# Weight loads that wait for the transposes issued ahead of them

## The chip, the cores and the metric

The kernel runs as one program on the 8 cores of one Trainium2 chip, cores 0 to 3 on one die and 4 to 7 on the other. The cores don't talk to each other. The metric is the device time of the slowest core in microseconds. Each core has TensorE (PE), VectorE (DVE), ScalarE (ACT), GpSimd (POOL) and SyncE (SP), which work in parallel and wait for each other through semaphores, and 16 DMA engines that they share. A DMA is issued by an engine's own program, here by POOL (with a cast from f32 to bf16) or by SP, and lands later.

## The reference, cut to what matters

One step of a four-layer streaming encoder over 2 prompts of 4096 frames and 8 samples of 16 frames, width 2048.

```
for l in range(4):
    mk, mv = rms_norm(mem) @ w_mem_kv
    z = rms_norm(x) @ w_in                      # 4864 columns
    a_val, a_glu, a_gate, q, k, v, b_gate, cq, c_gate = split(z)
    u   = a_val * sigmoid(a_glu)
    y_a = (swish(layer_norm(causal_dwconv31(u))) @ w_pw + b_pw) * silu(a_gate)
    y_b = window_attention(q, k, v, bias, sinks) * silu(b_gate)   # chunks c-2..c of 64 frames
    y_c = softmax(cq @ mk.T) @ mv * silu(c_gate)                  # 256 memory tokens
    x   = x + concat(y_a, y_b, y_c) @ w_out
y = rms_norm(x)
```

## The kernel before, in words

**Tiling.** Each core takes a quarter of one prompt (1024 frames and the 512 ahead of it, of which 128 fewer are needed with each layer) and one sample. Activations lie with features on the 128 partitions and frames along the row. A product of the projections is a *unit*, 128 output columns of a weight: `("in", l, m)` for m = 0 to 37, `("mkv", l, k)`, and `("wo", l, m)`. A unit is worked in two to seven tiles of frames of up to 512, each 16 matmuls deep, written by line 1454 (in), 1469 and 1473 (mkv), and 1631 to 1635 (wo). In the order of a layer come keys, values and queries (m 12 to 21), the memory units with the memory queries (m 30 to 33), the convolution inputs (m 4 to 7 in turn with 0 to 3), the gates of the convolution and of the memory part (8 to 11, 34 to 37), the gates of the window attention (22 to 29), then wo.

**Weights.** A unit's weight, 128x2048, is one DMA of POOL (line 1173), into one of six slots `ring`. The load of unit n is issued once the last product of unit n-6 is done; `w_land` tells PE that it is there. POOL also builds the Toeplitz matrices of the convolution (`CT`, line 1211), halves of its squares (`Sa`, line 1259), and issues a few other loads, all in one order.

**Side work.** Between the products of the units PE works the attention. A chunk c of 64 frames has the step `S` (scores in four groups, lines 1514 to 1520), then DVE adds bias and takes the maximum, ACT takes the exponential (line 1730), DVE divides (line 2023), SP issues `T`, a DMA transpose of the probabilities of the chunk from `P` to `PT` (tile hx, lines 1312 and 1314), and PE's `AV` (1541 to 1543) multiplies with the values. `P` and `PT` have two buffers each. The memory attention does the same for tiles t of 128 frames: `MS` (1557), `MT` (tile zb, line 1323), `MA` (1569). The letter s in place of c or t stands for the sample. The convolution runs beside them: `CV` (1581), `Sp` (1593, column sums of its output and of the squares), then a layer norm (`LS`, `LR`, `LT`) and `PW` (1606), which the first wo product needs.

**What sets the order.** `chart()` lists every step with an engine, an estimated duration, a rank and the steps it depends on. `Chart.run()` plays the list in estimated time and writes down, for each engine, the order in which the steps begin. The program is then emitted in these orders, and no engine reorders anything on the chip. The planner assumes a transpose of a chunk to land some 6 us after its issue (`moves=(2.9, 2.4)` behind a step of 0.5), and puts `AV` at least 8 us behind it (`LATE_T`).

Of the kernel before, what the change touches and what calls it, by code (L numbers as in the profile page):

```python
# [315 lines left out]


BANKS_HELD = {"main": 5, "score": 3, "conv": 2, "side": 2}
REACH = {PE: 0.23, ACT: 0.14, DVE: 0.16, POOL: 0.16}
LATE = 2.0  # L320
LATE_DMA = 4.0
# [3 lines left out]
class Chart:  # L325


    def __init__(self):
        self.steps = {}

    def add(self, eng, ev, took, rank, after=(), bank=None, frees=None, th=None, th_free=None, moves=None):
        self.steps[eng, ev] = (took, rank, [a for a in after if a is not None], bank, frees, th, th_free, moves)

    def run(self):
# [20 lines left out]
        used = [0] * 8  # L355
        bank_of = {}
        th_n, th_done, th_of = 0, {}, {}
        pipe = 0.0
        n_left = len(steps)

# [8 lines left out]
        while n_left:  # L369
            best = None  # L370
            for e, keys in waiting.items():
                pick = None
                for key in keys:
                    st = steps[key]
                    s = max(free[e], ready[key])
                    if pick is not None and s > pick[0] + 1e-9 and s > free[e] + 1e-9:
                        continue
                    if st[3]:
                        s = bank_time(st[3], s)
                    if st[5] and th_n >= 2:  # L380
                        s = max(s, th_done.get(th_n - 2, 1e9))
                    cand = (s, st[1], key)
                    if pick is None or (max(s, free[e]) < pick[0] - 1e-9) or (s <= pick[0] + 1e-9 and st[1] < pick[1]):
                        pick = cand
                if pick and (best is None or pick[0] < best[0]):
                    best = pick
# [20 lines left out]
            if moves:  # L407
# [2 lines left out]
                pipe = begin + size  # L410
                end = pipe + fixed * 0.4 + 0.3
            ended[key] = end
            if frees:
                banks[holds[frees]][1] = end + 0.15
            if th_free:
# [422 lines left out]
def item_no(l, c):  # L838
    return ITEM_NO[l, c]
# [80 lines left out]
def build_body(nc, es):  # L920
# [235 lines left out]
    with nc.Block() as block:  # L1156

        @block.gpsimd
        def _(g):
            e = Seen(g)  # L1160
            for ev in order[POOL]:
                kind = ev[0]
                if kind == "w":
# [4 lines left out]
                    elif 1 < n < NSLOT:  # L1168
                        e.wait_ge(x_land[n - 1], 16)
                    elif n >= NSLOT:  # L1170
                        full(e, bank_name(last_quarter(final[units[n - NSLOT]])))
                    src = w_in_d[l, m] if u == "in" else w_mkv_d[l, m] if u == "mkv" else w_out_d[l, m]
                    g.dma_start(out=ring[n % NSLOT][:], in_=src).then_inc(w_land[n % NSLOT], 16)  # L1173
                elif kind == "ca":
# [970 lines left out]
```

## Time and profile before

| | |
|---|---|
| runs, median (lowest, highest) | 2340.44 us (2334.72, 2559.51), 3 runs |
| profiled execution, its own time | 2341.75 us |
| its span (slowest core, 7) | 2340.1 us |
| spans of the 8 cores | 2291.2 to 2340.1 us |
| PE busy | 2206.1 us, 94% of the span |
| DVE, ACT, POOL busy | 1349.7, 986.8, 396.8 us |
| DMA moved | 325.42 MB, 139 GB/s mean |

The profile is of one execution, on core 7. PE is busy in nearly the whole span, so a microsecond counts only if PE stands idle in it, or works at a lower clock. The time beyond PE's busy time, 134 us, is the sum of its gaps. How long a DMA takes is told from its issue to its landing.

### The profile page before, as it was taken

The numbers are of one execution on the slowest core, as the hardware profiler recorded it, in microseconds if no ns is written. First come the engines' busy times: TensorE is split into PE (matmuls) and PEld (weight loads), VectorE is DVE, ScalarE is ACT, GpSimd is POOL, SyncE is SP. The second block draws the span as 40 slices with busy tenths as digits, with TensorE's granted clock in tenths as the row PEclk, the third lists the DMA queues.
The fourth block names the chain that finished last, engine by engine and source line by source line (L and its number), as shares of the span: only waits on it lengthen the run. The fifth ranks groups of instructions, "written<-read, shape, count | busy, mean of one in ns | idle before, by whom it ended". The sixth has DMA issues, their size and how long they took to land.

```text
span 2340.1 us, 46725 instructions; the slowest of 8 cores (2291.2 to 2340.1 us)
## 1 busy us (share of the span) xinstructions
PE 2206.1 (94%) x15004; PEld 1293.6 (55%) x15004; DVE 1349.7 (58%) x4027; ACT 986.8 (42%) x2889; POOL 396.8 (17%) x486
## 2 busy tenths in 40 slices
PE   5899999899999999888999999899999999988996
PEld 4655555444545665544555566555555576655664
DVE  5625898833363368766344536678634525887445
ACT  4325556513341355544234235455334234554333
POOL 0110242000002104300000210341000221420003
PEclk9999999999999999989999999999999999999998
DMA  9577778737865778695587688978387598974665
GB/s 242 127 122 118 132 132 138 92 68 177 203 166 114 124 127 144 109 106 94 103 200 189 141 133 144 103 132 148 81 191 218 130 164 126 141 124 104 135 153 169
DMA packets 346286, 325.42 MB, mean 139 GB/s; under 512 B 234368, under 2 KB 294208, under 8 KB 343488
## 3 DMA queue, kind: packets, MB, share of 16 engines
q0 software_dynamic: 42080, 141.63, 38.6%
q1 hardware_dynamic: 303968, 180.82, 34.9%
q8 instruction: 125, 2.05, 0.4%
q14 instruction: 113, 0.93, 0.2%
HBM read 356.11 MB, written 61.81 MB: 179 GB/s over the span
## 4 chain that ended last, share of the span: by engine, by line
PE 68%; DVE 12%; DMA 8%; issue 6%; ACT 4%; SPq 1%; DVEq 0%; POOL 0%; ACTq 0%; POOLq 0%
PE ps L1454 39%; PE ps L1632 10%; PE ps L1635 10%; DMA cd<-cst 3%; DMA hx<-hx 2%; DMA za<-cd 2%; DVE hx L1860 2%; DVE hx L2023 2%; PE ps L1473 1%; PE ps L1469 1%; PE ps L1606 1%; PE ps L1581 1%; SPq L1314 1%; DVE za L2100 1%; DVE hx L2139 1%
## 5 line engine op out<-in xcount | busy, mean ns | idle before, releaser
L1454 PE MATMUL ps<-hx,ring 128*128 128x512 bf16 (+11 forms) x7536 | 1371.6, 337 | 18.1 <-DVE hx L1860 10.8
L1454 PEld LDWEIGHTS ps<-hx,ring 128*128 128x128 bf16 x7536 | 711.4, 99 | 548.4 <-issue 49.3
L1730 ACT ACTIVATE hx<-ps,negm 128x192 bf16<-128x192 f32 x608 | 249.5, 428 | 137.7 <-DVE negm L1999 102.0
L1632 PE MATMUL ps<-gy,ring 128*128 128x448 bf16 (+4 forms) x1536 | 306.5, 334 | 0.0
L1635 PE MATMUL ps<-gy,ring 128*128 128x448 bf16 (+6 forms) x1536 | 298.9, 337 | 0.0
L1999 DVE CUSTOM_DVE_ANT_0 ps<-ps,biasP_s,der 128x192 f32<-128x192 f32 x608 | 221.2, 421 | 73.1 <-PE ps L1518 57.9
L1173 POOL DMA_DIRECT2D ring<-w_in_r x152 | 83.3, 548 | 983.7 <-PE ps L1454 771.2
L1632 PEld LDWEIGHTS ps<-gy,ring 128*128 128x128 bf16 x1536 | 147.8, 97 | 118.1 <-issue 0.7
L1635 PEld LDWEIGHTS ps<-gy,ring 128*128 128x128 bf16 x1536 | 147.6, 98 | 117.0 <-issue 2.6
L1802 ACT ACTIVATE hx<-za,par 128x448 bf16<-128x448 f32 (+4 forms) x144 | 94.1, 654 | 268.9 <-DVE za L2122 268.9
L2131 DVE TENSOR_TENSOR za<-za 128x448 f32<-128x448 f32 (+6 forms) x180 | 106.6, 592 | 170.6 <-ACT za L1813 168.5
L1707 ACT ACTIVATE th<-ps 128x512 f32<-128x512 f32 (+6 forms) x192 | 98.2, 513 | 239.1 <-PE ps L1454 173.1
L2122 DVE TENSOR_TENSOR za<-ps,za 128x512 f32<-128x512 f32 (+6 forms) x192 | 112.0, 584 | 116.4 <-PE ps L1632 116.3
L1211 POOL TENSOR_TENSOR za<-maskJ_s,wc 128x1280 bf16<-128x1280 bf16 x64 | 150.2, 2347 | 60.1 <-PE ps L1581 51.0
L1923 DVE SCALAR_TENSOR_TENSOR gt<-th,ps 128x448 bf16<-128x448 f32 (+6 forms) x144 | 83.5, 580 | 124.1 <-ACT th L1707 123.3
L2023 DVE TENSOR_SCALAR hx<-hx,rec 128x192 bf16<-128x192 bf16 (+1 forms) x616 | 141.1, 303 | 8.9 <-DVE rec L2017 0.5
L1691 ACT ACTIVATE gy<-ps 128x448 bf16<-128x448 f32 (+6 forms) x105 | 50.3, 479 | 223.0 <-PE ps L1454 222.7
L1730 ACT ACTIVATION_READ_ACCUMULATOR hx<-ps,negm 128x1 f32 x608 | 129.3, 213 | 0.0
L1173 POOL DMA_DIRECT2D ring<-w_out_r x64 | 33.8, 528 | 468.6 <-PE ps L1632 317.8
L1759 ACT ACTIVATE zb<-ps,mneg 128x256 bf16<-128x256 f32 (+1 forms) x168 | 77.8, 474 | 46.8 <-DVE mneg L2032 45.8
L1813 ACT ACTIVATE za<-za 128x448 f32<-128x448 f32 (+6 forms) x180 | 95.2, 529 | 4.8 <-DVE za L2131 4.8
L1514 PE MATMUL ps<-hx,gy 128*128 128x192 bf16 x304 | 68.4, 247 | 22.0 <-ACT hx L1730 9.4
(176 smaller groups left out, 2332.0 us busy)
## 6 DMA issues: line engine op xcount, KB each, us to landing
ring<-w_in_r POOLq DMA_DIRECT2D x152, 512.0 KB, 7.3
ring<-w_out_r POOLq DMA_DIRECT2D x64, 512.0 KB, 7.0
ring<-w_mkv_r POOLq DMA_DIRECT2D x32, 512.0 KB, 8.9
xscr<-za SPq DMA_DIRECT2D x48, 256.0 KB, 3.3
xscr<-za SPq DMA_DIRECT2D x48, 232.0 KB, 7.0
za<-xb SPq DMA_DIRECT2D x8, 1024.0 KB, 12.7
za<-xscr SPq DMA_DIRECT2D x32, 256.0 KB, 6.1
za<-xscr SPq DMA_DIRECT2D x32, 232.0 KB, 6.2
```

The source lines that it names most:

```text
L1173: g.dma_start(out=ring[n % NSLOT][:], in_=src).then_inc(w_land[n % NSLOT], 16)
L1211: g.tensor_tensor(out=toe[gp % 2], in0=maskJ[:].rearrange("p (j h) -> p j h", j=16).unsqueeze(1).to_broadcast([128, 10, 16, 8]), in1=w.uns ...
L1454: mm_ = pe.matmul(ps[:, 0:n], lhsT=wt[:, 128 * k:128 * k + 128], rhs=hT[:, k, t0:t0 + n], start=k == 0, stop=k == KC - 1)
L1632: mm_ = pe.matmul(ps[:, 0:nm], lhsT=w, rhs=y, start=False, stop=q == 3 and k == 3)
L1635: mm_ = pe.matmul(ps[:, 0:n], lhsT=w, rhs=y, start=q == 0 and k == 0, stop=False)
L1707: ac.activation(out=t[:, 0:n], in_=ps[:, 0:n], func=AF.Tanh, scale=0.5).then_inc(th_set, 1)
L1730: x = ac.activation(out=P[b][:, o:o + 192], in_=ps[:, 192 * kv:192 + 192 * kv], func=AF.Exp, bias=negm[b][:, q:q + 1], scale=-1.0, accum_o ...
L1813: ac.activation(out=sqt[r % 2][:, 0:n], in_=x[:, 0:n], func=AF.Square).then_inc(xo_sq, 1)
L1999: x = dv.tensor_tensor_reduce(out=sc, in0=sc, in1=b, scale=-1.0, scalar=der[l % 2][:, o + q:o + q + 1], op0=ALU.add, op1=ALU.min, accum_ou ...
L2023: x = dv.tensor_scalar(out=p, in0=p, scalar1=rec[a % 2][:, q:q + 1], scalar2=None, op0=ALU.mult)
L2122: dv.tensor_tensor(out=x[:, 0:n], in0=ps[:, 0:n], in1=x[:, 0:n], op=ALU.add).then_inc(ps_done(ev), 1)
L2131: dv.tensor_tensor(out=acc[:, a0:a0 + n], in0=acc[:, a0:a0 + n], in1=sqt[r % 2][:, 0:n], op=ALU.add).then_inc(acc_add, 1)
```

## The change

Two things are tied to one another. In the planner, a weight load (a step whose name begins with `w`) is not begun before the end of every transpose (`T` or `MT`) that has been begun so far in the plan (`turned`). A transpose would also have to keep a distance to the last weight load, but with `APART = -99.0` that rule never holds anything. For each load the planner notes in `turns` the last `T` and the last `MT` ahead of it. In the program, POOL then waits for the landing of these two ahead of the load (`pt_land`, `pmt_land`), in addition to the wait for the slot.

```diff
+APART = -99.0
...
         self.steps = {}
+        self.turns = {}
...
+        turned, weight, last_turn = 0.0, -9.0, {"T": None, "MT": None}
...
                     s = max(free[e], ready[key])
+                    if key[1][0] == "w":
+                        s = max(s, turned)
+                    elif key[1][0] in last_turn:
+                        s = max(s, weight + APART)
...
             ended[key] = end
+            if key[1][0] in last_turn:
+                turned, last_turn[key[1][0]] = max(turned, end), key[1]
+            elif key[1][0] == "w":
+                weight = s
+                self.turns[key[1]] = [ev for ev in last_turn.values() if ev]
...
                         full(e, bank_name(last_quarter(final[units[n - NSLOT]])))
+                    for t in c.turns[ev]:
+                        if t[0] == "T":
+                            a = item_no(*t[1:])
+                            e.wait_ge(pt_land[a % 2], 16 * (a // 2 + 1))
+                        else:
+                            a = mem_no(*t[1:])
+                            e.wait_ge(pmt_land[a % 2], 16 * (a // 2 + 1))
                     src = w_in_d[l, m] if u == "in" else w_mkv_d[l, m] if u == "mkv" else w_out_d[l, m]
```

The number of loads, transposes and products stays. Because the planner plays the list with the new rule, the orders of all five engines change in every layer. The first place is POOL's order in layer 3, at the weights of the units (in, 3, 7) and after. Here is what stood there: TENSOR_TENSOR is `CT`, CAST is `Sa`, the DMAs are weight loads, and in brackets stands what each waits for.

```order
L1211 TENSOR_TENSOR za<-maskJ_s,wc 128x1280 [waits ps_full6]
L1173 DMA ring2<-w_in_r 128x2048 [waits ps_full4]
L1259 CAST za<-cst0 128x268 [waits sq_read,ps_free6]
L1211 TENSOR_TENSOR za<-maskJ_s,wc 128x1280 [waits ps_full1]
L1173 DMA ring3<-w_in_r 128x2048 [waits ps_full3]
L1259 CAST za<-cst1 128x268 [waits sq_read,ps_free1]
L1211 TENSOR_TENSOR za<-maskJ_s,wc 128x1280 [waits ps_full4]
L1224 TENSOR_SCALAR u32<-u32 128x46 [waits ps_free3]
L1259 CAST za<-cst0 128x268 [waits sq_read,ps_free4]
L1211 TENSOR_TENSOR za<-maskJ_s,wc 128x1280 [waits ps_full1]
L1259 CAST za<-cst1 128x268 [waits sq_read,ps_free1]
L1211 TENSOR_TENSOR za<-maskJ_s,wc 128x1280 [waits ps_full4]
```

And here is what stands there now, around the same `CT` steps.

```order
L1230 TENSOR_TENSOR za<-maskJ_s,wc 128x1280 [waits ps_full4]
L1278 CAST za<-cst1 128x268 [waits sq_read,ps_free4]
L1230 TENSOR_TENSOR za<-maskJ_s,wc 128x1280 [waits ps_full6]
L1192 DMA ring4<-w_in_r 128x2048 [waits pt_land0,pmt_land0]
L1192 DMA ring5<-w_in_r 128x2048 [waits ps_full7]
L1192 DMA ring0<-w_in_r 128x2048
L1192 DMA ring1<-w_in_r 128x2048 [waits ps_full7]
L1192 DMA ring2<-w_in_r 128x2048
L1192 DMA ring3<-w_in_r 128x2048 [waits ps_full7]
L1278 CAST za<-cst0 128x268 [waits sq_read,ps_free6]
L1230 TENSOR_TENSOR za<-maskJ_s,wc 128x1280 [waits ps_full1]
L1278 CAST za<-cst1 128x268 [waits sq_read,ps_free1]
```

The load into slot 4 is that of (in, 3, 7). It waits for the landing of `T` of chunk 16 and `MT` of tile 8, and the five loads after it, which before were spread over the `CT` and `Sa` steps, follow at once.

The second place is PE's order in layer 3, from the scores `MS` of memory tile 8 (the first row, 128x256) to the first product with the weight of (in, 3, 7). Line 1473 is now what line 1454 was. The first part:

```order
L1576 MATMUL ps<-mkT,gy 128x256 x4
L1473 MATMUL ps<-hx,ring 128x208 x4
L1612 MATMUL ps<-za,onesblk_s 8x268 x2
L1473 MATMUL ps<-hx,ring 128x208 x12
L1600 MATMUL ps<-za 128x134 x10
L1473 MATMUL ps<-hx,ring 128x208 x4
L1560 MATMUL ps<-hx 128x512
L1561 MATMUL ps<-hx 128x512
L1562 MATMUL ps<-hx 128x512
L1612 MATMUL ps<-za,onesblk_s 8x268 x2
```

The second part follows directly on it. Its last row, 128x480, is that first product.

```order
L1506 MATMUL ps<-identb,hx 128x128 x4
L1600 MATMUL ps<-za 128x134 x10
L1612 MATMUL ps<-za,onesblk_s 8x268 x2
L1600 MATMUL ps<-za 128x134 x10
L1588 MATMUL ps<-zb,kvb 128x128 x8
L1600 MATMUL ps<-za 128x134 x10
L1560 MATMUL ps<-hx 128x512
L1561 MATMUL ps<-hx 128x512
L1562 MATMUL ps<-hx 128x512
L1612 MATMUL ps<-za,onesblk_s 8x268 x2
L1473 MATMUL ps<-hx,ring 128x480 x8
```

Before, `MS` of tile 8 came far behind (in, 3, 7), since the transposes of layer 3 were in the order T 8 to 17, MT s, T 18, MT 5 and on to MT 8 after T 22. Now they alternate, from T 13, MT 5 to T 19, MT 11. Of the 248 weight loads, 56 wait for a transpose that no load ahead of them has waited for, 16, 15, 14 and 11 of them in the layers 0 to 3.

## Rows read from the trace of the kernel before

**Rows 1.** Spans and granted TensorE clock of the cores: the least and the most.

```profile
core 5: 2291.2 us, clock 0.989
...
core 7: 2340.1 us, clock 0.981
```

**Rows 2.** Stages of core 7: start:end, length, busy us and count by engine, clock, DMA.

```profile
120.00:460.00 340.00, 323.82 (x2109) 177.54 (x2107) 236.95 (x825) 175.77 (x609) 66.54 (x73) 0.99 0.77 123
700.00:1080.00 380.00, 354.18 (x2339) 202.63 (x2340) 226.69 (x786) 166.74 (x586) 83.14 (x94) 0.96 0.79 121
1300.00:1620.00 320.00, 305.79 (x2218) 185.06 (x2217) 188.69 (x702) 143.94 (x526) 80.43 (x92) 0.98 0.83 132
1830.00:2180.00 350.00, 330.42 (x2518) 214.59 (x2516) 220.56 (x722) 159.45 (x534) 84.24 (x99) 0.98 0.78 131
```

**Rows 3.** Who PE waited for: us, times, longest. One of 32 rows, none names a weight load.

```profile
PE ps L1593 <- POOL za L1259: 12.1, 6, 9.0
```

**Rows 4.** Page, costliest groups: the weight loads on POOL.

```profile
L1173 POOL DMA_DIRECT2D ring<-w_in_r x152 | 83.3, 548 | 983.7 <-PE ps L1454 771.2
```

**Rows 5.** Tile ring: issue to landing of its loads.

```profile
DMA to landing us min/median/max: 4.9/7.3/39.6
```

**Rows 6.** Issue to landing of the transposes: line 1314, then line 1323.

```profile
DMA to landing us min/median/max: 3.7/5.7/41.5
...
DMA to landing us min/median/max: 3.0/4.3/19.6
```

**Rows 7.** DMA issues of 284 to 286 us: name, count, us to landing.

```profile
hx<-hx SPq DMA_TRANSPOSE x1, 4.0
```

**Rows 8.** The same of 1470.8 to 1474.5 us, after the first transpose there.

```profile
ring<-w_in_r POOLq DMA_DIRECT2D x1, 512.0 KB, 15.3
zb<-zb SPq DMA_TRANSPOSE x1, 18.6
```

**Rows 9.** The same of 1010 to 1020 us.

```profile
ring<-w_in_r POOLq DMA_DIRECT2D x1, 512.0 KB, 28.6
hx<-hx SPq DMA_TRANSPOSE x2, 37.3
```

**Rows 10.** Windows of core 7 in which PE stood, columns as in rows 2.

```profile
410.00:430.00 20.00, 12.50 (x73) 6.19 (x71) 12.22 (x42) 9.64 (x31) 0.53 (x1) 0.94 1.27 115
1030.00:1070.00 40.00, 24.38 (x117) 11.64 (x115) 22.44 (x66) 17.11 (x49) 1.59 (x3) 0.79 1.16 103
1510.00:1530.00 20.00, 11.02 (x60) 5.33 (x58) 7.88 (x26) 5.54 (x25) 4.76 (x4) 0.75 0.83 82
2090.00:2110.00 20.00, 14.75 (x96) 8.04 (x95) 16.60 (x64) 12.53 (x49) 2.74 (x5) 0.84 0.88 143
```

**Rows 11.** Layer 3, last score products of memory tile 4, and its transpose.

```profile
L1557 PE MATMUL ps<-mkT,gy x4: 273/273/273, 1958.4 to 1958.7; 128*128 128x256 bf16 x4
...
1967.09 1.22 SPq L1323 DMA_TRANSPOSE zb<-zb  x1
...
zb<-zb SPq DMA_TRANSPOSE x1, 5.6
```

**Rows 12.** The same of memory tile 5.

```profile
L1557 PE MATMUL ps<-mkT,gy x4: 272/272/283, 2033.1 to 2034.6; 128*128 128x256 bf16 x4
...
2044.85 5.95 SPq L1323 DMA_TRANSPOSE zb<-zb  x1
...
zb<-zb SPq DMA_TRANSPOSE x1, 8.9
```

**Rows 13.** Layer 2, memory tile 9, the same three rows.

```profile
L1557 PE MATMUL ps<-mkT,gy x4: 272/272/273, 1536.8 to 1537.9; 128*128 128x256 bf16 x4
...
1544.60 4.12 SPq L1323 DMA_TRANSPOSE zb<-zb  x1
...
zb<-zb SPq DMA_TRANSPOSE x1, 9.7
```

**Rows 14.** Chain that ended last: start us, us, what.

```profile
139.17 1.79 PE ps L1473 x32
```

## The prediction

> **What bounds the kernel now.** I read the cores first [rows 1]: the slowest, core 7, takes 2340.1 us and core 5 takes 2291.2, with the same program. So some 49 us of the time are not work but stalls that one core has and another has less of. Then I read the stages [rows 2]: PE is busy 323.8 of 340 us in layer 0's projections, 354.2 of 380 in layer 1's, 305.8 of 320 in layer 2's and 330.4 of 350 in layer 3's. The gaps are 16.2, 25.8, 14.2 and 19.6 us, 75.8 in all, and they lie where the attention is worked beside the projections. PE is the bound, and what it waits for there decides the result.
>
> The weights are not among it. No row of PE's waits names a DMA into ring [rows 3]. POOL issues each load when the slot is free, and stands idle 983.7 us ahead of the loads of w_in, mostly for PE [rows 4]. A load lands 7.3 us after its issue in the median [rows 5], and its slot was freed five units earlier, 20 to 60 us of PE's work. The transposes matter more. Those of the chunks land after 3.7 us at least, 5.7 in the median and 41.5 at most, those of the memory part after 3.0, 4.3 and 19.6 [rows 6]. One that stands alone takes 4.0 [rows 7]. A load and a memory transpose issued in the same 4 us take 15.3 and 18.6 [rows 8]. Around 1010 us two transposes take 37.3 in the median beside a load that takes 28.6 [rows 9], and just after it PE is busy for only 24.4 of 40 us, with the clock at 0.79 in the mean [rows 10].
>
> **The change, part by part.** Nothing is removed or added on PE, DVE and ACT: the same products, in another order. Added are waits on POOL, ahead of 56 loads of the 248, and the order that the planner makes of them. A wait that POOL passes costs well below a microsecond in a load that takes 0.548 us to issue [rows 4], so the waits by themselves are nothing, hidden under POOL's idle time. If that cover were gone, they would cost at most 56 x 0.5 = 28 us of POOL, and PE only what of it reaches the convolution (below).
>
> *Loads that come too late.* The rule holds back a load until the transposes ahead of it have landed, and a transpose that begins meanwhile holds it back again. The planner therefore collects loads and issues them late. A load is on time only if PE has enough work between the last scores of the transpose that it waits for and its first use. That work I count in columns of the new order, at the rate of one row: 32 products of 128 columns in 1.79 us [rows 14], 0.437 ns a column. What is needed is (a) from the end of the scores to the landing of the transpose, and (b) the load. For (a) the rows give, in layer 3, from 1958.7 + 0.3 to 1967.1 + 5.6, or 13.7 us [rows 11], and from 2034.6 + 0.3 to 2044.85 + 8.9, or 18.9 us [rows 12]; in layer 2 from 1538.2 to 1544.6 + 9.7, or 16.1 [rows 13]. I take 16.2, near the middle one. For (b) I take 0.5 + 7.3 [rows 4, 5]. Together 24.0 us. Five loads have clearly less (two more lack under 1 us and are left out):
>
> - layer 2, unit (in, 1): 47616 columns, 20.8 us, from the scores of memory tile 3. Late by 3.2.
> - layer 2, unit (in, 2): 36088 columns, 15.8 us, from memory tile 5. Late by 8.2.
> - layer 3, unit (in, 4): 48640 columns, 21.3 us, from chunk 10. Late by 2.7.
> - layer 3, unit (in, 0): 34336 columns, 15.0 us, from chunk 11. Late by 9.0, of which the 2.7 have passed already: 6.3.
> - layer 3, unit (in, 7): 16272 columns, 7.1 us, from memory tile 8. Late by 16.9.
>
> That is 37.3 us. Layers 0 and 1 have at least 27.7 us at each load, and lose nothing at this price. With the cheapest ends, 13.7 for (a) and 0.5 + 4.9 for (b) [rows 5, 11], it is 19.1 us in place of 24.0, and the sum is 3.3 + 4.1 + 12.0 = 19.4. With a transpose as slow as in rows 8, some 7 us from the scores and 18.6, and (b) as before, it is 33.4, and the three large ones alone are 17.6 + 18.4 + 26.3 = 62.3.
>
> *What queues behind the waiting load on POOL.* The `CT` and `Sa` steps of the convolution stand behind it, and `CV` and `Sp` on PE wait for them. PE waits 12.1 us for `Sa` now [rows 3]. Doubled is the upper end, nothing the lower; I take half, 6 us, as the largest stall, at (in, 7), covers its own `CT` and `Sa` steps.
>
> *The layer norm and `PW` before wo.* The last of `PW` now stands just behind the first wo product of layer 3 in PE's order, but 78 us of PE's work lie ahead of it, more than the convolution's end needed before. I take nothing; without this cover every microsecond of it would be PE's.
>
> *The clock.* Where PE stands long it drops: 0.79 over the 40 us of the longest stall, 1.00 in none of the windows with a stall [rows 10]. For one stall of 17 us I add 4 us, up to 8 if there are two.
>
> *What is relieved.* A load no longer starts while a transpose is in flight, so the slowest transposes should become faster. The four stalls of rows 10 hold 7.5, 15.6, 9.0 and 5.3 us of gap, 37.4 together, and they all lie near slow transposes. All of it is the upper end, none the lower. I take 60%, 22 us, as the loads that wait are then issued in a row, up to six of them, and the transposes behind such a row still meet them.
>
> For that the Trainium skill has a rule: in "DMA: Bandwidth & Descriptors", section "SWDGE vs HWDGE vs iDMA", the DMAs of GpSimd and those of SP feed different queues of each DMA engine, and it serves them in turn. By it a transpose beside a load would take at most about twice its 4.0 us, the relief would only be the step from 8 to 4, hidden behind the 8 us that the plan leaves, and the sum would be +47. The trace disagrees on the size, with 18.6 us [rows 8].
>
> The sum: 37.3 + 6 + 4 - 22 = 25.3 us. On the profiled execution's 2341.75 us it makes 2367.0. The median of the runs shown lies 1.3 below that execution, so I forecast 2366 us.
>
> **The rivals.**
>
> *The relief wins.* Loads and transposes apart, all 37.4 us of stalls go, and the late loads cost the cheapest end: -37.4 + 19.4 = -18.0, some 2322 us. For it speaks that the slowest core has the most of such stalls [rows 1, 10], and that every transpose lands faster, which shortens (a) too. Against it speaks that the new order puts the memory transposes of layer 3 close together, and (in, 7) is short of time at every price that the rows show. It decides if (a) falls below 13.7 us.
>
> *Nothing moves.* If the transposes have landed before the slot is free, the wait is met and only the order is new; the large stalls stay. Then the time is 2340. For it: most of the loads have 40 us and more of slack. Against it: five don't.
>
> *Starvation with slow transposes.* Loads in a row of up to six put 0.5 MB each in front of the next transposes, and (a) takes what rows 8 show. Then 62.3 + 12 for POOL + 8 for the clock, and 10 relieved: +72, or 2412 us. It decides from 33 us between scores and landed load. Against it: most transposes of the two layers land within 10 us.
>
> The same page, section "Rules for kernel authors", says to issue a DMA early and wait for it late, and that a transpose next to ordinary DMAs needs nothing. By it the change pays the late loads and gets nothing back: 37.3 + 6 + 4, or 2388 us. It lies between my forecast and the third rival, and its chance is in theirs. On the second half of it the trace disagrees [rows 7, 8].
>
> **How the numbers follow.** The forecast has a chance of 0.52, with its own range from 2340 to 2392. The relief has 0.18, nothing 0.10, slow transposes 0.20. The range is 2317 to 2412: below it lies a quarter of the relief's case, and above it half of the third rival's, some 0.15 to 0.2 in all. A change of 2% is 47 us, about what a measurement of this kernel can tell from none, so the bounds are 2294 and 2387. Faster than that needs all that divides core 7 from core 5: 0.04. Slower: 0.17 of the slow transposes and 0.09 of the forecast's upper part, 0.26. Within: 0.70.
>
> **What would show it.** PE's waits of the changed kernel should name a DMA into ring (or POOL's late issue of it) at the units (in, 2) of layer 2 and (in, 0), (in, 7) of layer 3, with 6 to 17 us each; the window of layer 3's projections should grow by 20 to 30 us, and those of layers 0 and 1 shrink, with fewer transposes above 15 us. The median landing of the transposes should fall from 5.7 towards 4. I'd be wrong if no such wait is there (then the slack was larger than the columns say), if layers 0 and 1 grow as well (then POOL's convolution steps are what waits), or if the transposes stay as slow (then the loads were not what slowed them).

## The result: a little faster, and where the time went

The change takes 2331.11 us (median of 21 runs), the kernel before took 2356.78 beside it (21 runs). The ratio is 0.9954, with a 95% interval from 0.9933 to 0.9975. So the change gains 0.46%, some 11 us, where I had forecast a loss of 25.3. The medians differ by more than the ratio, since in some executions some cores run at a lower clock from no stall of their own, and the ratio leaves most of these out; for means of my own further down I take *quiet* executions alone, those that the ratio keeps and in which no core's granted clock is below 0.979.

The first view is the cores of the profiled execution: the least, the slowest, and the one that was slowest before.

```profile
core 1: 2303.6 us, clock 0.987
core 2: 2332.4 us, clock 0.983
...
core 7: 2305.9 us, clock 0.986
```

Before, the cores lay between 2291.2 and 2340.1 us [rows 1]. Now they lie between 2303.6 and 2332.4. The spread fell from 49 to 29 us, and the mean over the eight cores did not fall at all: it was 2313.3 and is 2315.1. These are single executions, and 49 us was a wide one: over quiet executions slowest less fastest core is 34 to 39 us in the mean for the kernel before, on four chips, and 24.0 and 20.1 us for the change, on two. The metric is the slowest core, so the gain lies in the tail. This is the main reading, and the experiments below bear it out.

Was the rule at work? Here is what POOL's loads of weights waited for, on core 2: us in total, times, longest.

```profile
POOL ring L1192 <- DMA hx<-hx: 237.1, 27, 16.8
POOL ring L1192 <- DMA zb<-zb: 34.4, 9, 9.2
```

Loads stood 271.5 us for transposes in all, 36 times. The change does what it says. Now the landings of the transposes, first those of the chunks (line 1333), then those of the memory part (line 1342).

```profile
DMA to landing us min/median/max: 3.6/4.6/24.2
...
DMA to landing us min/median/max: 3.0/3.6/12.6
```

The medians fell from 5.7 to 4.6 and from 4.3 to 3.6, the longest from 41.5 to 24.2 and from 19.6 to 12.6 [rows 6]. Summed over the eight cores' traces and divided by eight, the landings of over 15 us fell from 3.6 to 1.6 a core for the chunks, and from 1.8 to none for the memory part. The traces also show which meetings the rule ends. Loads issued while a transpose is in flight fell from 55 to 6 a core, of 248. Transposes issued while a load is in flight fell only from 72 to 55, of 122, as a transpose waits for no load.

What PE waited for on core 2, among it the two rows that the prediction priced:

```profile
PE ps L1625 <- DVE za L2119: 17.2, 11, 4.5
PE ps L1612 <- POOL za L1278: 14.6, 8, 6.3
...
PE ps L1473 <- DMA ring<-w_in_r: 9.4, 4, 6.1
```

The last row is new: PE does wait for weights, four times, 9.4 us in all. The prediction had 37.3 there. The row above it was 12.1 us on the slowest core before [rows 3]. Since cores differ, I added such lists over all eight cores and divided by eight (us per core):

| PE waits for | before | change |
|---|---|---|
| a weight load | 0.0 | 6.6 |
| POOL's `Sa` (second squares), for `Sp` | 7.0 | 15.7 |
| DVE's `LT`, for `PW` | 14.0 | 16.1 |
| ACT's exponential, for the scores of another chunk or a projection's product | 6.2 | 0.9 |
| DVE after a projection's product, for scores | 4.1 | 0.0 |
| a transpose, for `AV` | 2.8 | 0.0 |
| all waits of PE | 104.7 | 109.8 |

The waits for transposes and nearly all of those for the exponential are gone, and waits for POOL and for weights have come in their place. The fifth row is a matter of order: 3.3 us of it are there as well with small loads (e10 below), and the change has 3.2 us of another wait in its place, of scores for DVE at line 2072. The stages of core 2, columns as in [rows 2]:

```profile
120.00:460.00 340.00, 327.47 (x2119) 181.53 (x2142) 236.75 (x834) 171.80 (x613) 66.51 (x73) 0.99 0.72 124
700.00:1080.00 380.00, 370.05 (x2462) 214.82 (x2488) 247.58 (x835) 179.83 (x609) 81.46 (x95) 1.00 0.71 123
1300.00:1620.00 320.00, 311.13 (x2244) 190.20 (x2266) 203.35 (x731) 154.09 (x544) 77.10 (x92) 0.99 0.79 131
1830.00:2180.00 350.00, 319.43 (x2475) 212.47 (x2473) 193.88 (x703) 150.63 (x520) 78.50 (x95) 0.96 0.74 123
```

PE's gaps were 16.2, 25.8, 14.2 and 19.6 us on core 7. On core 2 they are 12.5, 10.0, 8.9 and 30.6. The first three windows have over 20 fewer matmul records than weight loads into PE, so their gaps are even a little smaller than that. Layers 0 to 2 became smoother and layer 3 became rougher.

What makes core 2 the slowest now? One more of its waits, and where the chain that ended last has it from:

```profile
PE ps L1533 <- DVE cst L2081: 10.5, 2, 9.9
```

```profile
2070.87 18.27 DMA cd<-cst
```

And the DMAs issued from 2060 to 2071 us:

```profile
ring<-w_in_r POOLq DMA_DIRECT2D x3, 512.0 KB, 9.7
zb<-w_pw_r POOLq DMA_DIRECT2D x1, 512.0 KB, 18.4
cd<-cst SPq DMA_DIRECT2D x1, 134.0 KB, 18.3
hx<-hx SPq DMA_TRANSPOSE x1, 24.2
```

Three held loads go out in a row at 2060.4 us. A chunk's transpose issued 1.8 us later takes 24.2, the longest of all. With it a store of the convolution's output (`cd<-cst`) takes 18.3 and holds up DVE, and DVE the scores, 9.9 us. The load of the `PW` weight beside them isn't held by the rule, which takes steps named exactly `w` and not, as I had written, all whose name begins with it. Cores 0, 2 and 6 have this wait at 6.0 to 9.9 us, the five others have none above 0.6. They are the three slowest cores. When the change ran again (e16), core 7 alone had it, 8.1 us behind a store of 15.8, and core 7 was the slowest. On all four the same three loads go out ahead, and the transpose behind them takes 20.6 to 24.9 us. So what is left of the tail in these two executions comes for a good part from one transpose behind a row of loads, which the rule doesn't prevent.

### The profile page after: what moved, and what is told of

Same layout as the page of the kernel before. It is cut to its first block, busy times and chain, and to the rows that moved or that the text cites. A ratio compares the mean times of both kernels' runs of the same rounds, so it can differ in the third digit from the quotient of the medians.

```text
span 2332.4 us, 46665 instructions; the slowest of 8 cores (2303.6 to 2332.4 us)
## 1 busy us (share of the span) xinstructions
PE 2190.0 (94%) x14880; PEld 1295.8 (56%) x15004; DVE 1344.9 (58%) x4027; ACT 986.7 (42%) x2889; POOL 391.9 (17%) x486
## 4 chain that ended last, share of the span: by engine, by line
PE 74%; DVE 10%; issue 6%; DMA 5%; ACT 3%; SPq 1%; DVEq 0%; POOL 0%; ACTq 0%; POOLq 0%
PE ps L1473 44%; PE ps L1651 10%; PE ps L1654 10%; DMA ring<-w_in_r 2%; DVE hx L1879 2%; PE ps L1600 1%; DMA gy<-xb 1%; PE ps L1492 1%; PE ps L1488 1%; DMA za<-cd 1%; DVE za L2119 1%; PE ps L1533 1%; PE ps L1625 1%; DVE hx L2158 1%; DVE hx L2042 1%
## 5 line engine op out<-in xcount | busy, mean ns | idle before, releaser
L1473 PE MATMUL ps<-hx,ring 128*128 128x464 bf16 (+11 forms) x7451 | 1357.6, 335 | 30.1 <-DVE hx L1879 10.6
L1654 PE MATMUL ps<-gy,ring 128*128 128x512 bf16 (+6 forms) x1497 | 290.7, 336 | 2.9 <-DVE gy L2133 0.9
L2042 DVE TENSOR_SCALAR hx<-hx,rec 128x192 bf16<-128x192 bf16 (+1 forms) x616 | 135.6, 293 | 9.5 <-DVE rec L2036 0.9
L2018 DVE DVE_READ_ACCUMULATOR2_ANT negm<- 128x1 f32 x616 | 85.6, 139 | 0.0
```

The lines of the kernel that those rows point to most:

```text
L1473: mm_ = pe.matmul(ps[:, 0:n], lhsT=wt[:, 128 * k:128 * k + 128], rhs=hT[:, k, t0:t0 + n], start=k == 0, stop=k == KC - 1)
L1654: mm_ = pe.matmul(ps[:, 0:n], lhsT=w, rhs=y, start=q == 0 and k == 0, stop=False)
L2018: x = dv.tensor_tensor_reduce(out=sc, in0=sc, in1=b, scale=-1.0, scalar=der[l % 2][:, o + q:o + q + 1], op0=ALU.add, op1=ALU.min, accum_ou ...
L2042: x = dv.tensor_scalar(out=p, in0=p, scalar1=rec[a % 2][:, q:q + 1], scalar2=None, op0=ALU.mult)
```

## The experiments

After the result I had four theories. **A**: the waits keep loads and transposes apart, and that is the gain. **B**: the new orders are the gain, whatever the waits do. **C**: the orders gain, and the late loads take part of it back. **D**: the gain comes from one place, layer 3. After the first four runs **E** was added: separation gains as long as it costs nothing, and the rest of the waiting loses part of it again.

Beside the ratio with its interval stand two means over quiet executions: the mean of the eight cores' spans, and the slowest core's span. The chips differ by some 0.5%, so each row has the kernel before on the same chip beside it. These means have a bias: a kernel's own long stalls lower the clock too, and such executions drop out. e1 has none left, with a lowest clock of 0.968 to 0.978 where its ratio was taken.

| kernel | ratio to before, 95% | mean of cores, slowest | before, same chip |
|---|---|---|---|
| the change | 0.9954 [0.9933, 0.9975] | 2314.9, 2327.7 | |
| e1 orders only | 1.0134 [1.0078, 1.0190] | none quiet | 2314.5, 2334.0 |
| e2 waits only | 1.0017 [0.9971, 1.0063] | 2330.0, 2340.1 | same |
| e3 layers 0, 1 | 0.9983 [0.9946, 1.0020] | 2313.7, 2329.8 | same |
| e4 layers 2, 3 | 0.9961 [0.9929, 0.9994] | 2315.4, 2333.3 | same |
| e5 before again | 1.0013 [0.9959, 1.0068] | 2320.4, 2335.9 | 2318.5, 2337.7 |
| e6 rule once | 0.9932 [0.9894, 0.9971] | 2319.2, 2330.1 | same |
| e7 12 us | 0.9850 [0.9805, 0.9895] | 2301.0, 2310.5 | same |
| e8 16 us | 0.9857 [0.9806, 0.9907] | 2303.1, 2311.8 | same |
| e9 12 us, order only | 0.9962 [0.9919, 1.0006] | 2298.3, 2311.1 | 2308.0, 2325.1 |
| e10 before, small loads | 0.9822 [0.9784, 0.9861] | 2280.3, 2284.7 | same |
| e11 8 us | 0.9991 [0.9957, 1.0024] | 2307.8, 2323.2 | same |
| e12 24 us | 0.9967 [0.9932, 1.0001] | 2301.4, 2312.4 | same |
| e13 change, small loads | 0.9885 [0.9798, 0.9971] | 2297.3, 2302.4 | 2311.1, 2329.9 |
| e14 12 us again | 0.9892 [0.9837, 0.9946] | 2292.8, 2304.1 | same |
| e15 12 us, order only again | 0.9928 [0.9891, 0.9965] | 2300.8, 2315.8 | same |
| e16 change again | 0.9969 [0.9939, 1.0000] | 2310.2, 2321.0 | same |

### Orders alone, waits alone (e1, e2)

e1 has the change's orders and no waits in the program. e2 has the orders of before and the waits, each for the last transposes that the old plan had begun.

```diff
# e1
-                    for t in c.turns[ev]:
+                    for t in []:
# e2
-                        s = max(s, turned)
+                        pass
```

> The orders of the change on all engines, without the waits of the loads on the transposes in the program: a load is issued as soon as its slot is free and POOL reaches it. Theory A (the waits keep loads and transposes apart, and that is the gain): the gain is lost, and the late loads of layers 2 and 3 too; many transposes above 10 us again, ratio to the kernel before 1.000 to 1.005. Theory B (the new orders are the gain, the waits do little): the ratio stays at 0.993 to 0.997, as with the change. Theory C (the gain is in the order, and the late loads cost 7 us of PE a core): better than the change, 0.990 to 0.993, and no PE wait on ring.

> The orders of the kernel before on all engines, with the waits alone: each load waits for the last T and MT begun ahead of it in the old plan. Theory A: most of the gain is here, ratio 0.993 to 0.998, transposes beside loads fall from 98 of 118 towards 70, and the spread between the cores narrows from 49 us to about 30. Theory B: nothing or slower, 1.000 to 1.005, since POOL's convolution steps stand behind the waits without the planner knowing. In layer 3 no load is as late as in the change, so PE waits on ring for under 3 us.

e1 is 1.3% slower than before. Its chunks' landings of over 15 us are 6.5 a core. Its slowest core, what PE waits for, and one row of what ACT waits for:

```profile
PE ps L1533 <- ACT hx L1749: 28.9, 4, 22.4
PE ps L1612 <- POOL za L1278: 27.2, 10, 15.7
```

```profile
ACT hx L1749 <- DMA hx<-hx: 64.7, 9, 26.4
```

Scores stand behind an exponential, 22.4 us at once, and the exponential for a transpose that has to free its buffer, up to 26.4. PE still waits 3.5 us a core for weights in e1, so about half of what late loads cost comes with the order and not with the waits; A and C had none. The orders alone are no gain: B and C fall, for the change. e2 makes no difference (1.0017). Its chunks' landings of over 15 us are 1.0 a core, but `Sa` stands behind the waits on POOL, in orders that knew nothing of them:

```profile
PE ps L1612 <- POOL za L1278: 38.1, 14, 5.8
```

Over all cores that wait is 34.5 us, against 7.0 before and 15.7 in the change. The waits make the transposes faster, and the planner, which knows of them, halves their price on POOL. Neither part gains alone. e2 also shows the two sides of the waits apart, by the table: the mean of the cores rose by 15.5 us, and the slowest core's distance to it fell from 19.5 to 10.1.

### The rule in two layers (e3, e4)

```diff
# e3 (e4 with >= 2)
-                    if key[1][0] == "w":
+                    if key[1][0] == "w" and key[1][1][1] < 2:
...
-                self.turns[key[1]] = [ev for ev in last_turn.values() if ev]
+                self.turns[key[1]] = [ev for ev in last_turn.values() if ev and key[1][1][1] < 2]
```

> The rule, its orders and waits in layers 0 and 1 alone. The stalls of PE near slow transposes of layer 1 go in the change (388 to 382 us from the end of mkv to the gates in the median core), and layers 2 and 3 gave nothing. Theory A: the whole gain is here and more, as the late loads of layers 2 and 3 are left out: 0.991 to 0.996. Theory D (the gain is in layer 3, whose stage is 10 us shorter but whose wo stage is 12 us longer): 0.998 to 1.001.

> The rule in layers 2 and 3 alone. Theory A: no gain, 1.000 to 1.004, since PE waits 7 us a core on loads and 3 to 12 us at PW in front of wo. Theory D: 0.995 to 0.998, the gain of the change. If the parts add up, the ratios of this run and of the one with layers 0 and 1 multiply to 0.9954.

0.9983 and 0.9961; their product is 0.9944, and the whole change has 0.9954. The parts add up within their intervals. Each ratio lies where D had it (0.998 to 1.001 and 0.995 to 0.998) and outside of what A had (0.991 to 0.996 and 1.000 to 1.004). The quiet means say the reverse: the slowest core gains 4.2 us with the rule in layers 0 and 1 and 0.7 with it in 2 and 3, where PE waits 5.6 us a core for weights. The two measures disagree, and differences of this size are within the scatter, so the pair doesn't decide where the gain is made, and D stands open.

### The comparison's own scatter (e5)

> The kernel before, unchanged, run a second time as if it were another kernel. It prices the comparison itself: a ratio within 0.997 to 1.003 of 1, with 1 in the interval, makes the change's 0.9954 [0.9933, 0.9975] more than the scatter of two equal kernels. Under every theory 1.000. If instead it comes out 0.4% or more from 1, the gain is not to be explained at all. The profiled cores of before span 49 us from the shortest to the longest and those of the change 29 us: if the spread is the kernel's own, this run shows 40 us or more again; if it is chance of one execution, it may show 30.

1.0013 [0.9959, 1.0068], so 1 is inside. In its three quiet executions slowest less fastest core is 32.8 us in the mean, and the slowest core lies 15.5 us above the mean of the cores, against 17 to 19.5 for before on the four chips and 11 to 13 for the change. The spread belongs to the kernel.

### The rule, once for each load (e6)

A load waits for the transposes that had begun when its slot came free, and not for later ones.

```diff
-                        s = max(s, turned)
+                        held.setdefault(key, (turned, list(last_turn.values())))
+                        s = max(s, held[key][0])
...
-                self.turns[key[1]] = [ev for ev in last_turn.values() if ev]
+                self.turns[key[1]] = [ev for ev in held[key][1] if ev]
```

> The change with one part taken back: a weight load waits for those probability transposes only that had been begun when its slot came free, not for those that come into the order while it is held back; in the planner and in the program alike. Late loads, the largest cost in the prediction (+37.3 us), can then hardly occur: TensorE's waits for a load should fall from 6.6 us per core to under 1. If those late loads cost the change the time by which TensorE waits for them, 0.28% is gained on it, so 0.9926 (2331 times 0.997) against before; if keeping every load apart from every transpose is what gains (theory A), the transposes' landings of over 10 us rise again from 7.1 a core towards 10.5 and the ratio goes back to 0.999.

PE's waits for weights fall to 0.6 us a core and those for `Sa` to 4.9. The chunks' landings of over 10 us rise from 7.1 to 9.5 a core. The ratio, 0.9932, is that expected if late loads cost what PE waits for them, but the interval also holds the change's 0.9954, and by the quiet executions it is 0.9967 (2330.1 by 2337.7). It doesn't decide. What it does show is that late loads can be had away without loss.

### Holding a load back for a bounded time (e7, e8, e11, e12)

The planner holds a load back for at most `HOLD` us, and the program waits only for transposes landed by then in the plan. The four kernels differ in the number.

```diff
+HOLD = 12.0
...
-                        s = max(s, turned)
+                        s = max(s, min(turned, held.setdefault(key, s) + HOLD))
...
+                landed[key[1][0]].append((end, key[1]))
...
-                self.turns[key[1]] = [ev for ev in last_turn.values() if ev]
+                self.turns[key[1]] = [[ev for t, ev in row if t <= s + 0.01][-1] for row in landed.values() if any(t <= s + 0.01 for t, _ in row)]
```

> A load is held back by the planner for 12 us at most, and waits in the program only for the transposes that the plan has landed by then. Between the change and before: most loads still go out into a gap between transposes, none late. Theory A (waits keep loads and transposes apart, and that is the gain): slow landings lie between, 8 to 9 of over 10 us a core, and the ratio lies at 0.996 to 0.999. Theory E (the gain is made by the separation that costs nothing, and the rest of the waiting loses it again through late loads and POOL's steps behind them): 0.990 to 0.994, TensorE's wait for the second scaling back from 15.7 us a core to 9 or less and its wait for a load from 6.6 to under 1.

> The same with 16 us. Theory A: a little nearer to the change than the kernel with 12 us, 0.995 to 0.998. Theory E: as with 12 us, 0.990 to 0.994. If the two kernels, which differ in nothing but this number and so in the orders that follow from it, lie more than 0.5% apart, then what decides is how the orders happen to fall out (theory B), not how far loads and transposes are kept apart.

> The bound at 8 us. Theory E (a hold that is shorter than a load's slack costs nothing, and each transpose let past is a gain): between before and the kernel with 12 us, and nearer to the latter: 0.985 to 0.991. Theory B (how the orders fall out): anywhere from 0.98 to 1.0.

> The bound at 24 us: between the kernels with 12 and 16 us (0.985 and 0.986) and the change, which has none (0.995). Theory E: late loads begin to come, TensorE waits 1 to 4 us a core for loads and some 8 to 12 us for the second scaling back; ratio 0.987 to 0.993. Theory B: anywhere from 0.98 to 1.0.

12 and 16 us beat both kernels: 0.985 and 0.986, and with 12 us on a second chip 0.989 (e14), where the change has 0.9969. By the quiet executions the kernel with 12 us is 0.9883 and 0.9889 of before on the two chips. PE hardly waits for weights there (0.2 us a core), and its waits for POOL's `Sa` are 7.6 us. The sum of all its waits is 92.9 us a core, against 104.7 before. Its slowest core:

```profile
PE ps L1614 <- POOL za L1280: 15.0, 8, 7.3
PE ps L1627 <- DVE za L2121: 14.6, 11, 4.5
```

24 us give 0.9967 (0.9945 by quiet executions), and PE waited 0.3 us a core for weights, so the late loads that I expected there did not come. What grew is the wait of `PW` for the layer norm (DVE's `LT`), 23.1 us a core against 15.7 with 12 us. 8 us give 0.9991. That is not the smooth curve of E, which had 0.985 to 0.991 for 8 us: the kernel with 8 us has few waits for `Sa` (2.1 us a core), but new ones at other steps, 4.5 for `VT` (the transposes of values ahead of the attention) behind ACT, and 3.5 for `CV` behind a DMA. Part of what the number does is how the orders fall out (B).

### The same orders without the waits (e9, e14, e15)

e9 and e15 are the kernel with 12 us without the loop over `c.turns` in the program, as in e1. e14 is e7 again, on one chip with e15 and e16.

> The kernel that holds a load back 12 us at most (0.985 against before), with its orders and without its waits in the program: each load goes out as soon as its slot is free and the steps ahead of it on POOL are done. Theory A/E (the program has to keep loads and transposes apart, as it did for the change, whose order alone was 1.3% slower than before): landings of over 15 us rise from 1.8 a core to 4 or more, and the ratio is 0.993 or more. Theory B (this order is the better one by itself): 0.983 to 0.988, with the landings up all the same.

> The bound at 12 us, again, beside its order alone and the change on one chip. 0.985 to 0.990 if its first figure holds; theory A/E: ahead of its order alone by 0.6% or more.

> The same orders without the waits. Theory A/E: 0.994 or more, with 6 or more of all transposes' landings above 10 us for each 5 of the kernel with waits, and a spread between cores of 40 us as in the run before. Theory B: within 0.3% of the kernel with waits.

Orders alone have 0.9962 and 0.9928, with waits 0.9850 and 0.9892. Against the expectation, landings of over 15 us hardly differ (1.5 and 1.9 a core without, 1.8 in both with). What differs is how many chunk transposes have a load issued while they are in flight: 23 a core without the waits and 9 with them. By the quiet means the order brings 0.6% (2315.8 by 2329.9) and the waits another 0.5% (2304.1 by 2315.8). The ratios of e14 and e15 have intervals that overlap, but the two kernels ran on one chip, and compared with each other they differ by 11.7 us, with a 95% interval of some 3 to 20 (5 and 11 executions). So here, unlike in the change, the order is a gain by itself, and the waits add about as much. How the waits do it isn't shown: the landings are alike, and PE's waits are 88.8 and 94.8 us a core in this pair, 92.9 and 91.2 in the one before. A/E and B each have half of the time, and A's mechanism isn't seen in its half.

### What contention costs, what the waiting costs (e10, e13, e16)

Loads after the first six move 128 of 2048 columns, so the layers use wrong weights; e10 has the orders and waits of before, e13 those of the change.

```diff
+                    part = slice(None) if n < NSLOT else slice(0, 128)
-                    g.dma_start(out=ring[n % NSLOT][:], in_=src).then_inc(w_land[n % NSLOT], 16)
+                    g.dma_start(out=ring[n % NSLOT][:, part], in_=src[:, part]).then_inc(w_land[n % NSLOT], 16)
```

> The kernel before, with weight loads that move a sixteenth of their bytes (128 of 2048 columns; the first six, one for each slot, whole), so that its layers work with wrong weights: orders and waits are those of before. It bounds what loads take from the transposes and all else: if the relief that the prediction put at 37.4 us in all is there, TensorE's waits that hang on transposes (second scaling of the gates, parallel write, scores for room) go, the sum of the landings of probability transposes falls from 545 us a core to 400 or less (107 at some 4.0), and the ratio is near 0.984. If slow transposes were mostly off the path, the ratio is 0.992 or more. 0.975 would say that loads also hold up what the prediction left out (state transposes, POOL's own loads).

> The change, orders and waits, with weight loads that move a sixteenth of their bytes, as in the kernel before with small loads (0.9822, its fast runs within 0.1 us of each other). Nothing is slow or late then, so what it is above 0.9822 is what orders and waits cost without contention. If the change's gain is contention taken away (1.8% to be had) less a cost of waiting, it is 0.985 to 0.991: with the change at 0.9954, 0.4 to 1.0% of contention is then left in it. If its orders are as good as those of before, 0.982 to 0.984 and the change has left 1.2% of contention. Under 0.980, its orders would be the better ones by themselves, against what its order alone showed (1.0134).

> The change itself, unchanged, beside them: 0.9954 as before, at most 0.3% off. The kernel with the 12 us bound should be ahead of it by 0.5 to 1.0%.

The cores of e10, the most and the least, then those of e13, the least and the most:

```profile
core 1: 2284.7 us, clock 0.989
...
core 5: 2274.5 us, clock 0.991
```

```profile
core 1: 2292.8 us, clock 0.989
...
core 6: 2302.6 us, clock 0.986
```

With small loads the cores lie within 10 us of each other in both kernels, and slowest less fastest core is 10.0 and 8.5 us in the mean of the quiet executions, against 34.3 and 36.1 for before beside them. **Most of the spread between cores is made by the big loads.** POOL still takes 548 ns to issue one, so it isn't the issuing. The transposes of the chunks in e10:

```profile
DMA to landing us min/median/max: 3.7/3.8/11.3
```

The longest is 11.3 us, and before it was 41.5 [rows 6]. Small loads relieve every other DMA too, not the transposes alone, so what follows is the price of contention with the weight loads as a whole. The two kernels differ in one wait above all; e10's slowest core has

```profile
PE ps L1594 <- POOL za L1260: 3.3, 4, 1.5
```

and e13's

```profile
PE ps L1613 <- POOL za L1279: 13.9, 8, 5.6
```

Over all cores that is 2.2 against 13.5 us. With this the change can be taken apart, by the quiet ratios of the slowest core and 2330 us:

- Contention, before: 1 - 0.9826 (2284.7 by 2325.1) = 1.74%, or 40.5 us.
- Orders and waits without contention: 0.9882 (2302.4 by 2329.9) - 0.9826 = 0.56%, or 13.0 us.
- Left in the change, late loads among it: 0.9962 (2321.0 by 2329.9) - 0.9882 = 0.80%, or 18.6 us.

40.5 - 18.6 = 21.9 us are taken away, 13.0 are paid, and 8.9 remain as gain, 0.38%. Some 6 of the 18.6 are waits for late loads (5.8 in e16, 6.6 in the change's own trace), so some 28 us of contention went and 6 came back in that form. The three terms are from two chips, each beside its own kernel before. e13's figure rests on two quiet executions and its interval is wide, so the two terms that need it are good to a few microseconds. The gain needs e16 and before alone, and is firmer: e16's interval reaches 1.0000, the first one's 0.9975.

The same table says where the gain lies. On e16's chip the mean of the cores went from 2311.1 to 2310.2, so the average core gets back just what it pays. The slowest core's distance to the mean fell from 18.8 to 10.8 us, and that is the gain. For e10 the mean fell by 27.7 us and the distance by 12.7 more: contention costs every core, and the slowest one most.

## Why the prediction was wrong, step by step

**The direction was wrong**: +25.3 us forecast, -11 measured, -8.9 by the account above. The rival that the relief wins had the sign, with 0.18. Its 2322 us was too much gain.

**Late loads, +37.3: mis-sized, 6.6 us a core (9.4 on the slowest).** The loads were indeed issued late and the places were right, the prices not. Unit (in, 7) of layer 3 came nearest. The chain that ended last on core 2, start and length:

```profile
1994.13 4.49 DMA zb<-zb
1998.66 0.47 issue
1999.15 10.25 DMA ring<-w_in_r
2009.39 0.24 issue
2009.63 3.36 PE ps L1473 x8
```

The scores of memory tile 8 ended at 1985.1. From there to the landed transpose 13.5 us passed and to the landed load 24.3; the prediction had 24.0. But PE on the same stretch:

```profile
1984.52 0.60 PE L1576 MATMUL ps<-mkT,gy 128*128 128x256 bf16 x4
...
2002.98 0.60 PE L1612 MATMUL ps<-za,onesblk_s 128*8 128x268 bf16 x2 [6.26 <-POOL za L1278]
2009.63 1.36 PE L1473 MATMUL ps<-hx,ring 128*128 128x480 bf16 x3 [6.05 <-DMA ring<-w_in_r]
```

I had given it 7.1 us of work by its columns. It was busy for 9.5 of the 18.2 us up to 2003.3, as short products take more than their columns (ten of 134 columns took 0.75 us here, and 0.59 by the rate used) and the granted clock was 0.82 there, and it stood 6.3 us for `Sa`. Only 6.1 remained for the load. Here is POOL:

```profile
1999.15 3.27 POOL L1192 DMA_DIRECT2D ring<-w_in_r  x6 [5.77 <-DMA zb<-zb]
2002.36 0.47 POOL L1278 CAST za<-cst 128x268 bf16<-128x268 f32 x1
```

`Sa` stands behind the waiting load and behind six issues of 3.27 us. So one late transpose holds PE up in two places one after the other, and the first hides much of the second. I had added them: 16.9 for the load, and 6 for POOL on top. Together they were 12.3.

The others nearly vanished. For (in, 0) of layer 3 I had 24.0 us from scores to landed load. The scores of chunk 11 ended at 1919.9, and its transpose and the load behind it went so:

```profile
1924.03 1.44 SPq L1333 DMA_TRANSPOSE hx<-hx  x1
```

```profile
hx<-hx SPq DMA_TRANSPOSE x1, 3.7
```

```profile
1928.23 0.53 POOL L1192 DMA_DIRECT2D ring<-w_in_r  x1 [9.56 <-DMA hx<-hx]
```

```profile
ring<-w_in_r POOLq DMA_DIRECT2D x1, 512.0 KB, 5.5
```

That is 13.8 us in all, and PE waited 0.8. The error has two parts. I priced (a) with three memory transposes of before [rows 11 to 13], also where the load waits for a chunk's. And I took rows in which a load was in flight beside the transpose, which is what the change does away with. The saving and the cost hung on one number, and I had used its old value for the cost. For (in, 2) of layer 2, the wait was 1.2 us, where the prediction had 8.2. There the whole way took 23.0 us, from 1436.4 to 1459.4, but PE stood 4.9 of it for `Sa`, and was busy for some 17.0, not 15.8.

**POOL's steps behind the waits, +6: too small.** Over the cores `Sa` costs 8.7 us more than before, 15.7 against 7.0, and 11.3 more where no contention blurs it (13.5 against 2.2). In e2 it was 27 more. That step deserved a large price: `CT` and `Sa` are short and needed at once, and each load's wait is theirs too.

**Layer norm and `PW`, 0: nearly right**, 2.1 us more. **The clock, +4**: it was 0.73 in the mean from 1985 to 2010 us, where PE worked only 10.3 us, and over the whole execution 0.983 on the slowest core, against 0.981. No cost shows in the whole.

**Relief, -22: mechanism right, size somewhat too small.** Taken away were some 28 us. The whole to be had was 40.5 us against the 37.4 that I had read off four windows [rows 10]. That they lie so near is partly luck, since e10 relieves every DMA in every layer and the windows are four stalls of one core. 28 of 40.5 is 69%, against the 60% taken. The reason given for taking less than all, slow transposes behind a row of loads, was right: the slowest cores of the change stand there.

**The page's rule.** I had weighed the Trainium skill, "DMA: Bandwidth & Descriptors", section "Rules for kernel authors", by which a transpose next to ordinary DMAs needs nothing, and given it 2388 us. I had misread it: the page says so beside two transposes that corrupt each other, of what a right result needs, and I took it for a rule on time. Read as one, it would be wrong here: with loads a sixteenth as large the median landing is 3.8 in place of 5.7 us, and the kernel is 1.8% faster (e10). The advice to issue early and wait late fits better: 12 us of waiting beat waiting without a bound.

**What I didn't see at all** is where the account is made. I had read that core 7 takes 49 us more than core 5 and is the metric [rows 1], and then worked the costs out as if each fell on the slowest core beside a fixed relief. A cost that all cores pay and a gain that goes to the unlucky one are not the same kind of number. The signs that I had named came in part: new waits at the three units, fewer transposes above 15 us, a median near 4. Of the 6 to 17 us forecast at each unit only (in, 7) had its 6.1. The growth of layer 3 came on three cores. From its first memory product (lines 1469 and 1473, now 1488 and 1492) to its last wo product the median core took 445.2 us, and 443.8 before, but cores 0, 2 and 6 took 454 to 459, where no core had taken more than 446.9.

## What to carry to other kernels

Where several cores run one program and the slowest counts, first ask which events differ from core to core: a change that costs each core a little and takes such events away can still win, and the waits that only the slowest cores have show which events are left. When a change separates two kinds of transfers, price what waits for them with the durations after the separation, and add waits only after asking whether one hides the other. Bound such a wait in the plan, since the steps behind it on the engine wait too (`Sa`, above): here a load held back 12 us at most gave 1.1 to 1.5%, one held back without a bound 0.3 to 0.5%.

## What the runs showed of the hardware

**Big loads slow transposes, and set the cores apart.** A chunk's transpose took 3.7 us at least and 4.0 with no load in flight [rows 6, 7], 3.8 in the median with loads of 32 KB about it, 5.7 with those of 512 KB, and up to 41.5. I had expected that to cost time. That the loads also make most of the spread between cores, 10 us with small ones and 34 with large ones on one chip, I had not.

**A pair of neighbouring cores can lose clock alone.** In the profiled execution of e12, cores 2 and 3 had a granted clock of 0.81 from some 60 to 230 us, with PE busy throughout, and core 0 of the same die had 1.00. Core 2, then core 0:

```profile
180.00:200.00 20.00, 19.82 (x104) 10.50 (x105) 9.28 (x49) 7.88 (x31) 1.06 (x2) 0.81 0.88 136
```

```profile
180.00:200.00 20.00, 20.00 (x143) 11.38 (x141) 10.48 (x58) 10.50 (x42) 1.06 (x2) 1.00 0.61 106
```

The memory products of layer 0 (lines 1490 and 1494 there), the same work in every core, took these two 104.2 us and the six others 87.5. The four executions of e12 with this pair low and all else high took 2322 to 2334 us on the slowest core, its six quiet ones 2310 to 2314. In other executions it was cores 0 and 1 (0.974 and 0.976 in one of e9). The Trainium skill, "TensorE: Matmul & The Clock Gate", section "Seeing it yourself", tells of a current limiter that takes a whole die to 13/16 of the clock, 0.81. The level agrees. That it takes the whole die did not hold here. A gain of 0.5% is smaller than this effect, so the clock of each core has to be read before two times are compared.
